# Decay logit's magnitude on VectorE instead of ScalarE, and the last two rope tiles in other PSUM banks

## The diff under test

The magnitude of a decay logit was made by ScalarE (Abs), ahead of Exp and Ln. Now VectorE makes min(z, 0) and 2 min(z, 0) - z = -|z| in two operations, which also evacuates the logit's bank; ScalarE starts with the Exp, and VectorE's later subtraction reads SBUF. VectorE does this for heads 0 and 1 around the log decay of head 0 behind `my` 0, and for heads 2 and 3 around that of head 2 behind `my` 4. Apart from that the last `qr` and `qs` of each group leave ring F for banks 6 and 7; what follows in ring F moves on by two places in each group.

```diff
@@ plan_psum
             for pl in range(2):
-                T.ring(('qr', g, hb * 2 + pl), 'F', F)
-                T.ring(('qs', g, hb * 2 + pl), 'F', F)
+                if hb and pl:
+                    T.tile(('qr', g, 3), 6)
+                    T.tile(('qs', g, 3), 7)
+                else:
+                    T.ring(('qr', g, hb * 2 + pl), 'F', F)
+                    T.ring(('qs', g, hb * 2 + pl), 'F', F)
@@ act_program, softplus
-                act.wait_ge(*T.full('z', g, h))
-                act.wait_ge(*(T.done('z', g, h - 1) if h else (o_ready, 4 * g + 4)))
-                n = act.step(e.activation(TMP[:, 0, :], T[('z', g, h)], AF.Abs))
-                act.wait_step(n)
-                n = act.step(e.activation(TMP[:, 0, :], TMP[:, 0, :], AF.Exp, scale=-1.0))
+                act.wait_ge(*T.done('z', g, h))
+                n = act.step(e.activation(TMP[:, 0, :], TMP[:, 0, :], AF.Exp))
                 act.wait_step(n)
                 e.activation(TMP[:, 0, :], TMP[:, 0, :], AF.Ln, bias=1.0, scale=1.0).then_inc(z_soft, 1)
@@ dve_program
+            def decay_magnitude(g, h):
+
+                dve.wait_ge(*T.full('z', g, h))
+                dve.wait_ge(*((log_sum, 4 * g + h) if h else (o_ready, 4 * g + 4)))
+                dve.wait_step(dve.step(e.tensor_scalar(TMP[:, 1, :], T[('z', g, h)], 0.0, None, ALU.min)))
+                e.scalar_tensor_tensor(TMP[:, 0, :], TMP[:, 1, :], 2.0, T[('z', g, h)], ALU.mult, ALU.subtract).then_inc(T.empties('z', g, h), 1)
+
             def log_decay(g, h):
 
                 dve.wait_ge(z_soft, 4 * g + h + 1)
-                if h:
-                    dve.wait_ge(log_sum, 4 * g + h)
-                else:
-                    dve.wait_ge(o_ready, 4 * g + 4)
-                e.scalar_tensor_tensor(TMP[:, 1, :], T[('z', g, h)], 0.0, TMP[:, 0, :], ALU.min, ALU.subtract).then_inc(T.empties('z', g, h), 1)
-                dve.wait_ge(*T.done('z', g, h))
+                dve.wait_step(dve.step(e.tensor_tensor(TMP[:, 1, :], TMP[:, 1, :], TMP[:, 0, :], ALU.subtract)))
                 for i in range(4):
                     dve.wait_ge(out_stored[i], 32 * g)
                 e.tensor_tensor_scan(EB(h), KEEP[:, :], TMP[:, 1, :], 0.0, ALU.mult, ALU.add).then_inc(log_sum, 1)
@@ dve_program, the loop over c of the gate stage, behind the multiply of my c
+                    if c % 4 == 0:
+                        decay_magnitude(g, c // 2)
                     if c % 2 == 0:
                         log_decay(g, c // 2)
+                    if c % 4 == 0:
+                        decay_magnitude(g, c // 2 + 1)
```

## The computation

```python
log_a = jax.nn.log_sigmoid((a_lr @ w_gla_a2 + b_gla_a2).astype(jnp.float32)) / GLA_TAU
...
b = jnp.cumsum(gi, axis=2)                      # gi: log_a in chunks
...
q_rope = apply_rope(q[..., MLA_NOPE:], cos[:, :, None], sin[:, :, None])
# apply_rope: concatenate([x1 * cos - x2 * sin, x2 * cos + x1 * sin])
...
g_gla, g_mla = jnp.split(jax.nn.sigmoid(gate_logits + b_gate), N_BRANCH, axis=-1)
return (g_gla * y_gla + g_mla * y_mla) @ w_out
```

## Where the time went without the edit

| | |
|---|---|
| time, three runs | 1378.06 us median (1375.15 to 1421.26) |
| the profiled execution's own time | 1373.33 us |
| its span, slowest core | 1371.5 us |
| spans of the eight cores | 1363.9 to 1371.5 us |
| mean granted TensorE clock | 0.995 to 0.997 of full speed |
| TensorE matmuls busy | 1295.2 us, 94% |
| VectorE busy | 746.9 us, 54% |
| ScalarE busy | 784.0 us, 57% |
| chain that ended last | TensorE 73%, ScalarE 10%, issue 7%, VectorE 5%, DMA 3% |

### One profiled run, no edit

One profiled execution on the slowest core, in us unless ns is written; L12 is line 12 of the kernel. 1 busy time (PEld: TensorE's weight loads), 2 busy tenths in 40 slices (PEclk: granted clock), 3 DMA queues, 4 the chain that ended last, 5 costly groups with the idle time before them and its releaser, 6 DMA issues.

```text
span 1371.5 us, 24788 instructions; the slowest of 8 cores (1363.9 to 1371.5 us)
## 1 busy us (share of the span) xinstructions
PE 1295.2 (94%) x8129; PEld 656.6 (48%) x8226; DVE 746.9 (54%) x1336; ACT 784.0 (57%) x1339; POOL 84.3 (6%) x158
## 2 busy tenths in 40 slices
PE   5889999999899999999989999999999999999996
PEld 3444456444444547444434454744443444456455
DVE  7754558465674556547545455654754334566235
ACT  3667767143578676423477867642347877757135
POOL 1000000000000000000000000000000000000000
PEclk9999999999999999999999999999999999999998
DMA  9928779999866768999872686899977128667881
GB/s 168 165 42 137 130 129 188 190 178 197 145 156 106 142 117 159 206 175 181 145 156 63 105 144 115 157 202 178 180 150 155 33 62 154 124 123 125 156 150 62
DMA packets 46474, 193.66 MB, mean 141 GB/s; under 512 B 6032, under 2 KB 11280, under 8 KB 29200
## 3 DMA queue, kind: packets, MB, share of 16 engines
q0 software_dynamic: 25760, 153.10, 66.6%
q1 hardware_dynamic: 20160, 38.54, 9.2%
q10 hardware_dynamic: 432, 0.44, 0.2%
HBM read 329.69 MB, written 15.47 MB: 252 GB/s over the span
## 4 chain that ended last, share of the span: by engine, by line
PE 73%; ACT 10%; issue 7%; DVE 5%; DMA 3%; ACTq 0%; DVEq 0%; SPq 0%; POOLq 0%
PE psb L487 46%; PE psb L795 4%; PE psb L713 4%; PE psb L694 4%; PE psb L499 4%; PE psb L523 3%; DMA ws<-wstream 2%; PE psb L692 2%; ACT AR L1153 1%; ACT TMP L966 1%; PE psb L743 1%; DVE TMP L1341 1%; DMA AR<-x 1%; ACT TMP L960 1%; PE psb L594 1%
## 5 line engine op out<-in xcount | busy, mean ns | idle before, releaser
L487 PE MATMUL psb<-Rb,ws 128*128 128x512 bf16 x2039 | 466.6, 379 | 11.7 <-ACT TMP L966 4.3
L487 PE MATMUL psb<-AR,ws 128*128 128x512 bf16 (+1 forms) x2040 | 393.6, 344 | 10.0 <-DMA ws<-wstream 3.0
L487 PEld LDWEIGHTS psb<-Rb,ws 128*128 128x128 bf16 x2096 | 201.9, 98 | 252.0 <-issue 20.4
L487 PEld LDWEIGHTS psb<-AR,ws 128*128 128x128 bf16 x2064 | 199.9, 98 | 185.1 <-issue 16.6
L1193 ACT ACTIVATE TMP<-psb 128x512 f32<-128x512 f32 x128 | 73.8, 603 | 204.2 <-PE psb L487 186.8
L1153 ACT ACTIVATE AR<-psb 128x1024 bf16<-128x1024 f32 (+1 forms) x144 | 139.0, 975 | 40.1 <-PE psb L692 38.2
L1710 POOL DMA_DIRECT2D ws<-wstream x148 | 78.8, 533 | 1235.2 <-PE psb L487 1074.2
L1659 DVE TENSOR_TENSOR AR<-TMP 128x512 bf16<-128x512 f32 x128 | 85.4, 687 | 71.3 <-ACT TMP L1193 71.3
L713 PE MATMUL psb<-AR,V 64*128 64x512 bf16 (+3 forms) x640 | 91.3, 345 | 5.8 <-ACT AR L1153 4.6
L694 PE MATMUL psb<-AR,KT 64*128 64x512 bf16 (+3 forms) x640 | 83.8, 345 | 8.1 <-DVE TMP L1594 4.5
L1075 ACT ACTIVATE AR<-R 128x256 bf16<-128x256 f32 (+1 forms) x86 | 36.5, 425 | 76.8 <-DVE R L1438 49.0
(11 more groups left out here) (187 smaller groups left out, 1589.2 us busy)
## 6 DMA issues: line engine op xcount, KB each, us to landing
ws<-wstream POOLq DMA_DIRECT2D x134, 1024.0 KB, 13.5
AR<-x_features SPq DMA_DIRECT2D x12, 512.0 KB, 48.5
h_spill<-AR SPq DMA_DIRECT2D x24, 256.0 KB, 27.6
out<-TMP SPq DMA_DIRECT2D x24, 256.0 KB, 3.1
R<-h_spill SPq DMA_DIRECT2D x24, 256.0 KB, 4.3
ws<-wstream POOLq DMA_DIRECT2D x7, 768.0 KB, 9.3
ws<-wstream POOLq DMA_DIRECT2D x10, 512.0 KB, 12.5
xin<-x SPq DMA_DIRECT2D x6, 512.0 KB, 13.4
```

Source lines behind the costliest of these rows:

```text
L487: ins = e.matmul(T[key][0:m, 0:cols.stop - cols.start], wv[:, kc, col0:col0 + m], rhs[kc][:, cols], start=(kc == 0), stop=(kc == n - 1))
```

## Measured

Run time stayed within half a per cent, up by 0.42%.

| | before | after |
|---|---|---|
| time, median of 9 runs | 1377.64 us | 1382.85 us |
| ratio of after to before | | 1.0042 (95% interval 1.0033 to 1.0051) |
| the profiled execution's own time | 1373.33 us | 1382.15 us |
| its span, slowest core | 1371.5 us | 1380.3 us |
| spans of the eight cores | 1363.9 to 1371.5 us | 1369.3 to 1380.3 us |

The change made the kernel slower by 0.42%, about 5.8 us by the ratio, inside the forecast range.

A forecast was written before the change was run, and what follows sets the result against it. The prediction took TensorE, busy 94% of the span, as the bound: 5 us more at the gate stage less 3 us at projection end, about 2 us more. It forecast 1379 us, 8 times in 10 between 1372 and 1387.

The forecast's parts named there:

- The bound: Whole kernel: TensorE, busy 94% of the span, bounds it; only its waits at projection end and gate stage count.
- The gate stage, direction and mechanism: Gate stage, heads 1 and 3: VectorE's two operations enter ScalarE's chain to gate 7, outweighing the Abs; 5 us more.
- a short wait of TensorE for the evacuation of a decay logit: Gate stage, decay logit 1: this wait goes, but that only lengthens the wait behind it.
- The gate stage, size: Eighth gate tile: 1.5 us enters against at most 0.67 saved; wait 1.3 becomes about 2.6 us, 5 us in all.
- a later first Exp: Gate stage, head 0: VectorE's operations start behind a multiply, so the Exp comes near 1123.9 instead of 1123.44.
- The rope tiles: Projection end: banks 6 and 7 save about 1.8 us in third group, 1.1 in first, none in last; 3 us.
- The sum: Whole kernel: 5 us lost at the gate stage less 3 gained at projection end, about 2 us more.

## Review

### Why the prediction was right, and where its steps failed

The main cause of the measured loss (ratio 1.0042): in the gate stage VectorE makes the magnitude of decay heads 1 and 3 (two operations, 1.5 us) ahead of the multiply of branch tile 1 or 5, on whose end ScalarE's gates 3 and 7 wait. TensorE's wait for gate tile 7, between 1.0 and 1.3 us in the four groups before, became 1.9 to 2.0 us. With nothing else of the changed kernel altered but these two operations put behind the multiply, the wait fell to 0.4 us and the kernel took 1370.72 us against 1373.64 before (0.9976, interval 0.9966 to 0.9986), instead of 1.0042.

- *The bound.* The prediction let only TensorE's waits at two places count, the end of the projections and the end of the gate stage. VectorE had 21 us more work and ScalarE 8 us less, and neither number shows in the time; the order in which VectorE's work comes does. The two places were nearly all of the waits that changed: those for ScalarE in the gated linear attention behind the gate stage grew too, but only from 2.9 to 3.6 us. The bound left out what the clock does behind a wait (below).
- *The gate stage, direction and mechanism.* It said that the two operations enter ScalarE's chain to gate 7 and outweigh the Abs that leaves it, 5 us more in four groups. Right in mechanism, but for a short wait of TensorE for the evacuation of a decay logit that was to go: TensorE's waits before hold none. The Trainium skill, "TensorE: Matmul & The Clock Gate", section "Architectural detail: the array is 16× 32×32, not 1× 128×128", says that ScalarE's and VectorE's queues are strictly first in, first out; the trace agrees, as the multiply of branch tile 5 began at 1151.28, right behind the magnitude, although its gate had been ready since 1146.4 (gate 5's last operation).
- *The gate stage, size.* The wait for gate tile 7 was put at 2.6 us and measured 2.0; in all it grew by 3.6 us and not by 5. The term that was mis-sized is the 1.5 us of the two operations: they cost 1.10 us of idle ScalarE, as 0.4 us of them passed while ScalarE was still at work on the decays of the head before. They enter twice ahead of gate 7 (heads 1 and 3) while three Abs leave it (heads 0 to 2), where the prediction set one against one. Its 1.3 us was this difference (1.5 less 0.67) and 0.46 us for a later first Exp, which measured 0.37 (2.19 instead of 1.82 us from the start of the first multiply). From the first multiply to gate 7 the stretch grew by 0.83 us in the last group, not 1.3.
- *The clock, missed.* The prediction had no term for TensorE's clock. In the profiled execution of the changed kernel eight half-clock stretches of 3.4 us, on seven of eight cores, followed the longer waits for gate tile 7, each worth 1.7 us (24 matmuls in 7.03 instead of 5.34 us). With the magnitudes moved and the banks left as they were, there were twelve. In the three kernels whose waits at that place were 1.3 us or less there were none. The forecast range was 15 us wide and would have held the time with or without this cost, so the agreement says little about the sum. It is partly luck as well: the overstated wait made up for some of the missed cost.
- *The rope tiles.* Putting the last two rope tiles in other banks was to save 1.8 us in the third group, 1.1 in the first and nothing in the last, 3 us in all. With the bank move alone the kernel took 1371.87 us against 1373.64 (0.9988), 1.8 us less. The third group's wait of 1.86 us went as said, and the last group gained next to nothing as said. The first group's 1.1 us failed: the wait for VectorE (1.22 us) went, and one of 1.72 us for ScalarE came one step later. There ScalarE's table load and Exps set the pace, which the prediction had seen in the last group only. In the changed kernel two of the eight cores also had a half-clock stretch behind this wait, and took 1.66 us longer than the other six from there to the gate stage; in the 16 passes of the two other kernels with the bank move there was none.
- *The sum.* 5 less 3 made 2 us, and added to the 1378.06 us measured before that is 1380 and not the 1379 of the forecast; the measured difference is 5.8 us by the ratio. The parts agree with the whole: with only the magnitudes moved the ratio was 1.0060, with only the banks changed 0.9988, their product is 1.0048, against 1.0042 (1.0033 to 1.0051).

With only the magnitudes moved the kernel lost 0.60%, 8.2 us. On the mean of the eight cores and of the runs the span grew by 6.7 us (1367.8 to 1374.5), and the profiled execution accounts for it: 3.6 us of waits for gate tile 7, 2.5 us of half clock (12 stretches on 8 cores, 1.7 us each) and 0.6 us of waits in the gated linear attention. The span of the slowest core grew by 7.1 us (1371.9 to 1379.0). What lies between this and the 8.2 us of the ratio stays open. For the whole change the sum is less complete. Between the two profiled executions the mean core's span grew by 6.5 us (1368.0 to 1374.5): 3.6 us of waits less the 2.0 us gained at the scores, 0.6 us in the gated linear attention, and 2.3 us of half clock (11 stretches). That leaves 2 us, and no run shows what they are.

### What to carry to other kernels

Moving an operation to a less busy engine is judged by its place in that engine's queue, and not by busy shares: look for what stands behind it there and who waits for that. Here the kernel lost 0.42% with two operations ahead of a multiply that another engine waited for, and gained 0.24% with the same two behind it. And when a wait for one tile is taken away, ask which wait ends next: of 4.5 us of waits for rope tiles 2.5 us only became waits for ScalarE.

### What the runs showed of the hardware

TensorE's granted clock fell to half (1.2 GHz) for 3.4 us behind some waits of 2.0 us at the end of the gate stage, though TensorE was busy on both sides of them. It did so behind 8 of 24 such waits in one kernel and 12 of 24 in the other (three groups on each of eight cores), never behind the 16 waits of 1.9 us of the first group, and never behind the 96 waits of 0.4 to 1.3 us at that place in the other three kernels. Elsewhere it also fell behind shorter waits: behind 2 of 24 waits of 1.72 us, and once behind three waits of 1.5 to 1.6 us close together. One such stretch costs 1.7 us, nearly as much as the wait.
